# Places of the small mixer tiles, earlier FFN2 weight loads, and w_down's product two chunks behind gate and up

**Profile.** How to read it: one execution, slowest core, us unless ns; L and a number is a source line. 1 busy time by engine, 2 the same in 40 slices (tenths; PEclk the granted TensorE clock), 3 DMA queues, 4 the chain that set the end, 5 groups by cost and what they waited for, 6 DMA issues and landing times.

```text
span 1008.1 us, 11987 instructions; the slowest of 8 cores (1000.8 to 1008.1 us)
## 1 busy us (share of the span) xinstructions
PE 974.9 (97%) x4461; PEld 796.3 (79%) x4461; DVE 704.6 (70%) x901; ACT 438.7 (44%) x654; POOL 380.4 (38%) x203
## 2 busy tenths in 40 slices
PE   5999999999999999999999999999999999999986
PEld 5888888888888888887788888888778788767774
DVE  5896876766766766737887657772679666659875
ACT  6752544244244234233343433652344613677663
POOL 0227666736736636404645214300000051016543
PEclk9999999999999999999999999999999999999999
DMA  8203353332332332189973336003322776679980
GB/s 250 85 1 116 103 157 95 115 105 94 115 104 95 115 104 96 73 256 312 305 218 124 95 96 184 12 1 105 87 56 75 152 151 220 198 235 304 295 271 21
DMA packets 99931, 141.03 MB, mean 140 GB/s; under 512 B 20801, under 2 KB 69122, under 8 KB 98466
## 3 DMA queue, kind: packets, MB, share of 16 engines
q1 hardware_dynamic: 90658, 122.80, 40.8%
q10 hardware_dynamic: 9024, 17.30, 5.5%
q0 software_dynamic: 192, 0.16, 0.1%
HBM read 119.44 MB, written 20.81 MB: 139 GB/s over the span
## 4 chain that ended last, share of the span: by engine, by line
PE 77%; DVE 7%; DMA 6%; issue 4%; ACT 4%; POOL 2%; SPq 1%; POOLq 0%; DVEq 0%; ACTq 0%
PE bank L93 23%; PE bank L95 23%; PE bank L94 23%; DMA f_down<-w_down 3%; DMA down<-w_down 2%; DVE conv_sum L1360 1%; PE bank L2025 1%; DVE f_w_lo L2178 1%; POOL f_d_lo L2244 1%; ACT f_w_hi L2172 1%; DMA a_x<-x 1%; DVE w_lo L1084 1%; PE bank L1505 1%; PE bank L594 1%; PE bank L1470 1%
## 5 line engine op out<-in xcount | busy, mean ns | idle before, releaser
L93 PE MATMUL bank<-b_hi,a_w_hi 128*128 128x512 f32 x560 | 217.8, 389 | 0.0
L94 PE MATMUL bank<-b_lo,a_w_hi 128*128 128x512 f32 x560 | 217.8, 389 | 0.0
L95 PE MATMUL bank<-b_hi,a_w_lo 128*128 128x512 f32 x560 | 217.8, 389 | 0.0
L93 PE MATMUL bank<-down_hi,act_hi 128*128 128x512 f32 x308 | 120.2, 390 | 3.1 <-DVE down_lo L828 2.8
L95 PEld LDWEIGHTS bank<-b_hi,a_w_lo 128*128 128x128 f32 x560 | 105.1, 188 | 21.9
L94 PEld LDWEIGHTS bank<-b_lo,a_w_hi 128*128 128x128 f32 x560 | 105.1, 188 | 21.8
L93 PEld LDWEIGHTS bank<-b_hi,a_w_hi 128*128 128x128 f32 x560 | 105.1, 188 | 21.7
L95 PE MATMUL bank<-down_hi,act_lo 128*128 128x512 f32 x308 | 119.9, 389 | 0.0
L94 PE MATMUL bank<-down_lo,act_hi 128*128 128x512 f32 x308 | 119.9, 389 | 0.0
L803 POOL TENSOR_TENSOR down_sum<-down,down 128x1024 f32<-128x1024 f32 (+1 forms) x30 | 74.5, 2485 | 106.6 <-DVE down_lo L828 96.1
L351 POOL TENSOR_TENSOR a_w_sum<-raw_up 128x512 f32<-128x512 f32 x50 | 72.1, 1452 | 110.7 <-PE bank L95 51.0
(11 more groups left out here) (293 smaller groups left out, 1848.1 us busy)
## 6 DMA issues: line engine op xcount, KB each, us to landing
raw_act<-act_scratch ACTq DMA_DIRECT2D x30, 512.0 KB, 5.2
act_scratch<-act_sums SPq DMA_DIRECT2D x11, 1280.0 KB, 4.5
proj_raw<-w_in SPq DMA_DIRECT2D x48, 256.0 KB, 6.5
raw_up<-w_up SPq DMA_DIRECT2D x11, 1024.0 KB, 7.6
f_down<-w_down SPq DMA_DIRECT2D x11, 1024.0 KB, 15.0
f_raw<-w_gate SPq DMA_DIRECT2D x11, 1024.0 KB, 13.0
f_raw<-w_up SPq DMA_DIRECT2D x11, 1024.0 KB, 15.4
raw_gate<-w_gate SPq DMA_DIRECT2D x10, 1024.0 KB, 6.2
```

The lines of the kernel that those rows point to most:

```text
L93: pe.matmul(out, w_hi, r_hi, start=first, stop=False)
L94: pe.matmul(out, w_hi, r_lo, start=False, stop=False)
L95: return pe.matmul(out, w_lo, r_hi, start=False, stop=last)
```

**Old kernel.**

- device time, 3 runs: median 1017.42 us (1014.37 to 1141.74)
- the profiled execution: its own time / its span: 1009.88 us / 1008.1 us
- spans of the 8 cores: 1000.8 to 1008.1 us, granted TensorE clock 0.996 to 0.999
- PE, DVE, ACT, POOL busy: 974.9, 704.6, 438.7, 380.4 us
- chain that ended last, by engine: PE 77%, DVE 7%, DMA 6%, ACT 4%, issue 4%, POOL 2%
- of it, f_down<-w_down (DMA): 3% of the span
- f_raw<-w_gate, f_raw<-w_up, f_down<-w_down: 11 loads each of 1024.0 KB; 13.0, 15.4, 15.0 us to landing
- f_w_lo on DVE (24): 3303 ns mean
- f_d_lo on POOL (11): 5112 ns mean

**Task.**

```python
x = x + 0.5 * swiglu(rmsnorm(x, norm_ffn1), w1_gate, w1_up, w1_down)
proj = rmsnorm(x, norm_mix) @ w_in
y_ml = mlstm_mixer(...)      # 4 heads x 128, both directions
y_na = na_mixer(...)         # 8 heads x 64, 8 x 16 window, relative bias
x = x + concatenate([y_ml, y_na]) @ w_out
x = x + 0.5 * swiglu(rmsnorm(x, norm_ffn2), w2_gate, w2_up, w2_down)   # d_ff = 2816
x = rmsnorm(x, norm_final)

def swiglu(x, w_gate, w_up, w_down):
    return (silu(x @ w_gate) * (x @ w_up)) @ w_down
```

**Modification.** The small tiles of the mixers (`ml_h`, `ml_squares`, `y_ml`, `y_mlT`) get other places, so that the place of raw slot 3 and the places of w_down slots 1 and 2 are free during the attention loop; raw chunk 3 and w_down chunks 1 and 2 are now loaded there. Raw slots go round in order. w_down's product of chunk c-2 follows gate and up of chunk c (before: c-1); the activation has three slots, and the split of w_down has a third slot for the last chunk. ScalarE writes the high part of w_down c in step c (before: c+1 in step c), and the queue takes w_down c-2 ahead of raw chunk c (before: behind it).

```diff
# mix
-    hs = mem.at("ml_h", 191.5, ...)      h_squares 193.5, y_ml 199.5, y_ml_t 201.5
+    hs = mem.at("ml_h", 207, ...)        h_squares 209,   y_ml 23,    y_ml_t 209
...
         for c in range(1, 3):
             prefetch.load(sp, c)
+        sp.wait_ge(bias_ready, PAIRS)
+        prefetch.load(sp, 3)
+        sp.wait_ge(n_max, 2 * STEPS)
+        for c in range(1, 3):
+            prefetch.load_down(sp, c)
# Prefetch
-    SLOT = (0, 1, 2, 0, 3, 1, 2, 0, 3, 1, 2)
+    SLOT = tuple(c % 4 for c in range(COUNT))
-        self.down ... (211, 87, 95)      self.w_hi ... (103, 39)
+        self.down ... (211, 39, 47)      self.w_hi ... (103, 87)
# finish
-    d_hi, d_lo: 2 slots (23, 71);  a_hi, a_lo: 2 slots
+    d_hi, d_lo: 3 slots (23, 71, 191);  a_hi, a_lo: 3 slots
+    d_slot = lambda c: 2 if c == COUNT - 1 else c % 2
...
     def sync(sp):
+        load_weights(sp, 4)
         for name in mixed_in.y_ready:
             sp.wait_ge(*name)
         sp.dma_start(g_all[:], ...).then_inc(final_loaded, 16)
-        load_weights(sp, 3)
-        sp.wait_ge(mixed, HALVES)
-        weights.load_down(sp, 1)
-        weights.load(sp, 4)
-        weights.load_down(sp, 2)
         for c in range(5, COUNT):
+            load_down(sp, c - 2)
             load_weights(sp, c)
-            load_down(sp, c - 2)
         load_down(sp, COUNT - 2)
         load_down(sp, COUNT - 1)
...
     # scalar: high_down
-            if c >= 2:
+            if 2 <= c < COUNT - 1:
                 act.wait_ge(down_done, c - 1)
     # scalar, step c
-            if c >= 2:
-                act.wait_ge(down_done, c - 1)
-            act.activation(a_hi[:, c % 2], ...).then_inc(a_high, 1)
-            if c + 1 < COUNT:
-                high_down(c + 1)
+            if c >= 3:
+                act.wait_ge(down_done, c - 2)
+            act.activation(a_hi[:, c % 3], ...).then_inc(a_high, 1)
+            if 0 < c < COUNT - 1:
+                high_down(c)
+            if c == COUNT - 2:
+                high_down(COUNT - 1)
...
     # tensor, step c
             gate_up(c, range(QK, KD)).then_inc(done, 1)
-            if c:
-                down(c - 1)
+            if c >= 2:
+                down(c - 2)
         turn(COUNT - 1)
+        down(COUNT - 2)
         down(COUNT - 1)
```

More of the change, by code:

```diff
@@ L1546, in mix @@
     mask = mem.at("ml_mask", 203.5, [P, DIRS, P])
[L1547 to L1550, removed]
+    hs = mem.at("ml_h", 207, [P, MLH, MLD])
+    h_squares = mem.at("ml_squares", 209, [P, MLH, MLD])
+    y_ml = mem.at("y_ml", 23, [P, MLH, MLD])
+    y_ml_t = mem.at("y_mlT", 209, [P, MLH, P])
     gn = mem.at("ml_gn", 156.75, [P, MLH, MLD])
@@ L2125, in __init__ @@
         self.raw = [mem.at(f"f_raw{i}", at, [P, KD, 2, self.CHUNK]) for i, at in enumerate((175, 119, 135, 191))]
-        self.down = [mem.at(f"f_down{i}", at, [P, 2, D]) for i, at in enumerate((211, 87, 95))]
-        self.w_hi = [mem.at(f"f_w_hi{i}", at, [P, KD, BANK], F32R) for i, at in enumerate((103, 39))]
+        self.down = [mem.at(f"f_down{i}", at, [P, 2, D]) for i, at in enumerate((211, 39, 47))]
+        self.w_hi = [mem.at(f"f_w_hi{i}", at, [P, KD, BANK], F32R) for i, at in enumerate((103, 87))]
         self.w_lo = [mem.at(f"f_w_lo{i}", at, [P, KD, BANK], F32R) for i, at in enumerate((159, 55))]
@@ L2188, in finish @@
     junk = mem.at("f_junk", 207, [P, D])
-    silu, act_tile = mem.at("f_silu", 155.5, [P, 2 * P]), mem.at("f_act", 156.5, [P, 2 * P])
+    silu, act_tile = mem.at("f_silu", 207, [P, 2 * P]), mem.at("f_act", 208, [P, 2 * P])
     w_hi, w_lo, w_ready = weights.w_hi, weights.w_lo, weights.w_ready
-    d_hi = [mem.at(f"f_d_hi{i}", at, [P, 2, D], F32R) for i, at in enumerate((23, 71))]
-    d_lo = [mem.at(f"f_d_lo{i}", at + 8, [P, 2, D], F32R) for i, at in enumerate((23, 71))]
-    a_hi, a_lo = mem.at("f_a_hi", 151.5, [P, 2, 2, P], F32R), mem.at("f_a_lo", 153.5, [P, 2, 2, P], F32R)
+    d_hi = [mem.at(f"f_d_hi{i}", at, [P, 2, D], F32R) for i, at in enumerate((23, 71, 191))]
+    d_lo = [mem.at(f"f_d_lo{i}", at + 8, [P, 2, D], F32R) for i, at in enumerate((23, 71, 191))]
+    d_slot = lambda c: 2 if c == COUNT - 1 else c % 2
+    a_hi, a_lo = mem.at("f_a_hi", 151.5, [P, 3, 2, P], F32R), mem.at("f_a_lo", 154.5, [P, 3, 2, P], F32R)
     g_all = mem.at("final_g", 19, [P, D])
@@ L2243, in gpsimd @@
             pool.wait_ge(d_high, c + 1)
-            pool.tensor_tensor(d_lo[c % 2][:], weights.down[c % RING][:], d_hi[c % 2][:].bitcast(F32), ALU.subtract)\
+            pool.tensor_tensor(d_lo[d_slot(c)][:], weights.down[c % RING][:], d_hi[d_slot(c)][:].bitcast(F32), ALU.subtract)\
                 .then_inc(d_ready, 1)
@@ L2253, in high_down @@
             act.wait_ge(weights.down_loaded[c % RING], 16 * (c // RING + 1))
-            if c >= 2:
+            if 2 <= c < COUNT - 1:
                 act.wait_ge(down_done, c - 1)
-            act.activation(d_hi[c % 2][:], weights.down[c % RING][:], ACT.Copy).then_inc(d_high, 1)
+            act.activation(d_hi[d_slot(c)][:], weights.down[c % RING][:], ACT.Copy).then_inc(d_high, 1)
         def statistic(i, out, beside=lambda: None):
@@ L2291, in scalar @@
             act.wait_ge(act_turned, c + 1)
-            if c >= 2:
-                act.wait_ge(down_done, c - 1)
-            act.activation(a_hi[:, c % 2], act_bank(c)[:, 0:2 * P].rearrange("p (f t) -> p f t", t=P), ACT.Copy).then_inc(a_high, 1)
-            if c + 1 < COUNT:
-                high_down(c + 1)
+            if c >= 3:
+                act.wait_ge(down_done, c - 2)
+            act.activation(a_hi[:, c % 3], act_bank(c)[:, 0:2 * P].rearrange("p (f t) -> p f t", t=P), ACT.Copy).then_inc(a_high, 1)
+            if 0 < c < COUNT - 1:
+                high_down(c)
+            if c == COUNT - 2:
+                high_down(COUNT - 1)
         statistic(1, junk)
@@ L2332, in vector @@
             dve.wait_ge(a_high, c + 1)
-            dve.tensor_tensor(a_lo[:, c % 2], act_bank(c)[:, 0:2 * P].rearrange("p (f t) -> p f t", t=P),
-                              a_hi[:, c % 2].bitcast(F32), ALU.subtract).then_inc(a_ready, 1)
+            dve.tensor_tensor(a_lo[:, c % 3], act_bank(c)[:, 0:2 * P].rearrange("p (f t) -> p f t", t=P),
+                              a_hi[:, c % 3].bitcast(F32), ALU.subtract).then_inc(a_ready, 1)
             if c + 2 < COUNT:
@@ L2387, in down @@
                 for f in range(2):
-                    last = split_product(pe, y_bank(half)[:], a_hi[:, c % 2, f], a_lo[:, c % 2, f], d_hi[c % 2][:, f, cols],
-                                         d_lo[c % 2][:, f, cols], c == 0 and f == 0, c == COUNT - 1 and f == 1)
+                    last = split_product(pe, y_bank(half)[:], a_hi[:, c % 3, f], a_lo[:, c % 3, f], d_hi[d_slot(c)][:, f, cols],
+                                         d_lo[d_slot(c)][:, f, cols], c == 0 and f == 0, c == COUNT - 1 and f == 1)
                 if half == HALVES - 1 or c == COUNT - 1:
```

**Forecast.** The prediction took transfers to bound FFN2: 14 us moved out against 14 to 15 us of new queue idle time, plus a slightly earlier tail, summed to 1 to 2 us less. It stated 1014.5 us, range 1007 to 1021.

**After the run.** About level: a run takes 0.41% less time than it did.

| | before | changed |
|---|---|---|
| device time, median of 13 runs | 1016.03 us (1012.63 to 1141.74) | 1012.39 us (1009.79 to 1143.83) |
| ratio of the undisturbed runs | | 0.9959, 95% interval 0.9945 to 0.9973 |
| the profiled execution: time / span | 1009.88 / 1008.1 us | 1012.36 / 1010.6 us |

A forecast was written before the change was run, and what follows sets the result against it.

The forecast's parts named there:

- The prediction's sum: Whole kernel: after weighing moved transfers, queue idle time and tail, the end comes 1 to 2 us earlier.
- FFN2 is bound by its transfers, w_down comes too late: FFN2: a chunk's loads take 10.4 us, its products about 8.3; ScalarE waits 4.35 us for w_down before f_d_hi at 975.54.
- TensorE's idle time, 10 to 12 us, is the ceiling of the gain: FFN2: the change can gain at most TensorE's idle time in the stage, about 10 to 12 us.
- The queue loses its backlog: w_down 4 waits for f_d_lo 1, raw chunk 6 behind it, restart at 919 to 920: FFN2's load queue: empty at about 911, it restarts at 919 to 920, 8 or 9 us idle.
- The first gap: FFN2's load queue: early loads through by about 898, raw chunk 5 waits for a slot until 904.00, 6 us idle.
- the sum (914 and 4.98 us): Queue restart in FFN2: f_d_hi 1 moves to about 914, then f_d_lo takes 4.98 us, giving 919 to 920.
- Idle time against transfer moved, the last transfer as late as before, hence little gain: FFN2's load queue: 14 to 15 us of new idle time against 14 us of transfer moved out; raw chunk 10 at about 975.
- The tail: two f_d_lo in a row, the last product 1.5 us earlier: End of FFN2: two f_d_lo of 4.58 us in a row, last product from about 997.3 instead of 998.8.
- the prediction's own terms (985, 1.9 and 9.2 us): End of FFN2: chunk 9's turn at about 985, f_d_hi 1.9 us, then two f_d_lo of 4.58 us in a row.
- The strongest way to the other side: the new gate breaks the stream in every chunk: FFN2's queue: 2 us lost in each of eight chunks, about 1031 us; slower by over 2% had chance 0.03.
- The attention loop stays as it is: Attention loop, before FFN2: claimed unchanged despite the loads now issued there; no size given.

**Why the prediction was right on the time and wrong on the reason.**

The changed kernel is 0.4% faster (ratio 0.9959, 0.9945 to 0.9973); forecast were 1014.5 us, within 2%, and 1012.39 us were measured. **The main cause of the small gain:** of what FFN2 takes beyond TensorE's work only some 2 us were to be had from transfers, because right beneath them lies another limit that the change does not touch. VectorE's split of the gate and up weights (f_w_lo, 2.28 us alone) and GpSimd's split of w_down (f_d_lo, 4.5 us alone) do not run beside each other. Where transfers are in time, f_w_lo is held up in two of every four cases, to 5.8 and 6.4 us, and holds two chunks at 8.4 + 10.0 = 18.4 us. FFN2's length below is from the first silu to the last addition, the mean of the cores. With w_down's later loads cut to a quarter, hardly a wait for a transfer was left (0.8 us on one core), but the time stayed at 0.9960 of the kernel before and FFN2 came to 96.19 us, for 98.12 before and 97.18 changed; with f_d_lo cut to a quarter besides, the time fell to 0.9881 (0.9866 to 0.9896) and FFN2 to 87.24 us.

In the changed kernel itself the two limits take turns. On its slowest core two f_w_lo were held up, and from then on late raw weights set the pace (21.3 us of waits, chunks of 10.2 to 11.2 us), which also kept the later f_w_lo clear of f_d_lo: f_w_lo's busy time fell from 79.2 to 58.1 us and its idle time before it rose from 10.3 to 30.0 us. That is why taking one limit away alone gains so little.

How near the forecast time came is in part luck. The prediction's sum was 1 to 2 us less than before, which from 1017.42 us gives 1015.4 to 1016.4 us and not the 1014.5 us stated; the measured gain was some 4 us.

Point by point:

- *FFN2 is bound by its transfers, w_down comes too late.* True of the kernel before in part: ScalarE waited 14.8 us for w_down in five chunks, and the change ended that. But nine of its 20 whole f_w_lo were held up already, and with transfers in time and the same order of products FFN2 was only 3.2 us shorter (94.95 us).
- *TensorE's idle time, 10 to 12 us, is the ceiling of the gain.* **This is the step that failed.** The idle time was there (98.12 against the 87.24 us with both reasons cut), but no more than 1.9 of these 10.9 us came back with the transfers. Of the other 9.0 us, 6.3 went from the loop, where f_d_lo held f_w_lo up, and 2.7 from the tail, where one f_d_lo stood behind another. The forecast saw f_w_lo only as a row with a mean of 3.3 us and did not ask why instances of one shape took 2.3, 5.8 and 6.4 us.
- *The queue loses its backlog: w_down 4 waits for f_d_lo 1, raw chunk 6 behind it, restart at 919 to 920.* It did: w_down 4 went out at 922.07, that is 919.7 when FFN2's later start on that core (2.35 us) is taken off. That it fits so closely is luck: the sum (914 and 4.98 us) left out the 1.91 us of f_d_hi 1, which in turn began 2 us sooner (914.25, or 911.9), and f_d_lo 1 took 5.80 us. The first gap was smaller than the 6 us forecast (the DMA share of 894 to 904 was 1.01), and 11.4 us of 904 to 924 were idle.
- *Idle time against transfer moved, the last transfer as late as before, hence little gain.* The last transfers ended near 987 (985 without the later start) for 979 before, some 6 us later and not as late as before. The cancellation is real but did not decide the time. With raw chunks issued ahead of w_down again the gap closed (share 1.02 for 0.29 in 914 to 924), the 21 us of waits for raw weights vanished, and the time stayed: 0.9961 for 0.9959, with FFN2 1.0 us shorter. The other way round, with the added loads in the attention loop taken out again, the time was 0.9977 (0.9967 to 0.9988), so they were worth some 2 us; the two intervals overlap, and FFN2's length (97.00 and 97.18 us) shows no gain from them.
- *The tail: two f_d_lo in a row, the last product 1.5 us earlier.* That they stand in a row is right, the size is not. By the prediction's own terms (985, 1.9 and 9.2 us) the second would have ended at 996.1 and not at 997.3. It was three in a row on the slowest core, 14.43 us, and the last product began at 1001.34 (998.99 with the later start taken off) for 998.83 before. From the last f_silu to the end FFN2 took 11.82 us for 7.27. One more chunk of w_down's product now stands there, 12 products at 0.23 us or 2.7 us, moved and not added. The wait for the last f_d_lo is another part: with raw chunks issued first, giving that split to VectorE took the tail from 10.67 to 8.87 us. How the 4.6 us divide in the changed kernel was not measured.
- *The strongest way to the other side: the new gate breaks the stream in every chunk.* It did so between 904 and 924 and again at the end, at no price that the time shows.
- *The attention loop stays as it is.* The first f_silu came at 902.68 us, the mean of the cores, for 900.65 before; with raw chunks first and the same early loads it came at 900.69, so the early loads are not seen to delay it.

Where the second chunk of delay stood in the sum: with the new places, the early loads and the queue's new order, but w_down's product one chunk behind as before, FFN2 took 94.95 us and the kernel 0.9947 (0.9932 to 0.9962) of before. It is the best of the orders tried that leave the engines' work where it was, by 2.2 us of FFN2 against the changed kernel; by the time alone the two are not told apart. The delay bought shorter steps at the start (4.7, 6.1, 8.4 for 6.0, 7.7, 10.3 us) and paid for them in the tail.

One thing stays open. Timed, the change gave some 4 us; FFN2 in the two profiled executions only 0.94 us on the mean, and nothing on the slowest cores. For each of the variants too the time fell by 1 to 2 us more than FFN2's length. All these lengths come from one execution each, and that of the kernel before (1009.88 us) was faster than its 13 timed runs, though within what it took beside the variants (1009.0 to 1013.38 us). A part lies in how alike the cores are: in timed executions of the kernel before the slowest core was 3.1 to 3.4 us above their mean, and 1.8 to 2.5 us with raw chunks first, with a quarter of the loads, with a quarter of f_d_lo, or one chunk behind. In the changed kernel it was 3.6 us, so there this explains nothing, and the rest is not known.

**What to carry to other kernels.**

Before taking a stage's idle time for what one cure can give, ask what would bind with that cure complete: a run with the suspected bytes left out says so at once, here 2 us and not 11. Look at the spread of one instruction's durations, not at its mean: one shape at 2.3, 5.8 and 6.4 us was an engine waiting inside its instruction, and lay in this page as busy time. Cut one cause at a time and then both: here two limits of nearly the same length hid each other. A product put one chunk further behind does not vanish, it stands at the end, with what prepares it.

**What the runs showed of the hardware.**

Two subtractions of 128 x 2048 floats, one on VectorE and one on GpSimd, each with both inputs in SBUF, did not run beside each other at all. Alone VectorE's took 2.28 us and GpSimd's 4.50. In the kernel with w_down's product one chunk behind, one of VectorE's that began inside GpSimd's ended 2.15 us after GpSimd's end both times (973.06 after 970.91, 979.70 after 977.55) and showed as 5.76 and 6.38 us; one of GpSimd's that began 0.34 us behind VectorE's showed 6.42 us and ended 4.49 us after VectorE's end (966.42). VectorE's f_a_lo, with one input in PSUM and one in SBUF, took 0.41 us at 972.99, inside GpSimd's, and 0.41 us at 963.82 outside it.

The Trainium skill, in "SBUF — State Buffer", section "Who interferes with whom", has this as a rule: a VectorE instruction with two SBUF inputs contends with a GpSimd instruction that reads SBUF, since its second input comes through the shared read interface, and the one that comes second waits for the whole of the other. The traces here agree in both directions (2.15 us after GpSimd's end, 4.49 us after VectorE's), and f_a_lo with its single SBUF input goes free at 0.41 us. The Trainium skill gives the fp32 two-input operation in "VectorE: DVE Perf Modes", in the section on the TRN2 errata, as (N+151)/0.96, an estimate of 2.29 us for 2048 elements; the traces have 2.28 us.

Neither engine's row tells of this as a wait. VectorE's f_w_lo, 24 of them, summed to 79.2 us of busy time in the kernel before and to 54.8 us with f_d_lo cut: at least 24 us of VectorE's busy time were waiting. What shows it is the range of one line's durations, in the kernel before (ns, shortest, median and longest; the shortest is of the half-size form):

```profile
L2178 DVE TENSOR_TENSOR f_w_lo<-f_raw,f_w_hi x24: 1219/2287/6374, 881.2 to 984.6; 128x2048 fp32r<-128x2048 f32 x20, 128x1024 fp32r<-128x1024 f32 x4
```
